# Summing the squares of r's second half on TensorE at the entries of the mixer and of the second up stage

**Trace summary.** One profiled execution on the slowest core, in us unless ns is written; L12 is line 12 of the kernel. 1 busy time (PEld: TensorE's weight loads), 2 busy tenths in 40 slices (PEclk: granted clock), 3 DMA queues, 4 the chain that ended last, 5 costly groups with the idle time before them and its releaser, 6 DMA issues.

```text
span 1070.3 us, 20128 instructions
## 1 busy us (share of the span) xinstructions
PE 1034.8 (97%) x8109; PEld 1012.3 (95%) x8109; DVE 700.2 (65%) x1053; ACT 511.2 (48%) x931; POOL 277.8 (26%) x214
## 2 busy tenths in 40 slices
PE   6999999999999999999999999999999999999796
PEld 6999999999999998888999999999999999999796
DVE  5889777776511269677695998877777741128843
ACT  5554555555412254434555645555555631226653
POOL 3114343431211142000323201443434021114311
PEclk8999999999999999999999999999999999999999
DMA  8314343335323303221234122343433542233002
GB/s 236 90 40 116 89 113 93 106 100 142 92 72 108 79 21 86 78 66 38 71 92 119 40 80 62 98 117 86 112 92 94 145 122 60 81 99 96 26 1 85
DMA packets 182679, 94.77 MB, mean 89 GB/s; under 512 B 11768, under 2 KB 180928, under 8 KB 182592
## 3 DMA queue, kind: packets, MB, share of 16 engines
q1 hardware_dynamic: 182576, 93.56, 31.7%
q10 hardware_dynamic: 16, 0.00, 0.0%
HBM read 91.15 MB, written 2.50 MB: 87 GB/s over the span
## 4 chain that ended last, share of the span: by engine, by line
PE 86%; DVE 9%; issue 2%; ACT 1%; DMA 1%; SPq 1%; POOL 1%; DVEq 0%; POOLq 0%; ACTq 0%
PE bank L1719 14%; PE bank L1721 14%; PE bank L1720 14%; PE bank L1840 10%; PE bank L1843 9%; PE bank L1842 9%; PE bank L1762 5%; PE bank L1770 2%; PE misc L1915 2%; PE misc L1840 2%; PE misc L1843 2%; PE misc L1842 2%; DVE x_lo L1171 1%; DVE w_split L1141 1%; PE misc L1990 1%
## 5 line engine op out<-in xcount | busy, mean ns | idle before, releaser
L1721 PE MATMUL bank<-h_hi,w_split 128*128 128x272 f32 x704 | 203.8, 290 | 0.0
L1719 PE MATMUL bank<-h_hi,w_split 128*128 128x272 f32 x704 | 203.0, 288 | 0.0
L1720 PE MATMUL bank<-h_lo,w_split 128*128 128x272 f32 x704 | 202.2, 287 | 0.0
L1141 DVE TENSOR_TENSOR w_split<-raw,w_split 128x1408 fp32r<-128x1408 f32 (+2 forms) x66 | 98.6, 1507 | 145.4 <-ACT w_split L676 145.4
L599 POOL TENSOR_TENSOR ssq<-ssq,sq 128x272 f32<-128x272 f32 x105 | 101.8, 970 | 233.9 <-ACT sq L681 227.7
L1720 PEld LDWEIGHTS bank<-h_lo,w_split 128*128 128x128 f32 x704 | 132.6, 188 | 0.1
L1719 PEld LDWEIGHTS bank<-h_hi,w_split 128*128 128x128 f32 x704 | 132.4, 188 | 0.1
L1840 PE MATMUL bank<-t_hi,even_blocks 128*128 128x272 f32 x432 | 126.0, 292 | 6.5 <-issue 3.7
L1721 PEld LDWEIGHTS bank<-h_hi,w_split 128*128 128x128 f32 x704 | 132.3, 188 | 0.0
L1843 PE MATMUL bank<-t_hi,even_blocks 128*128 128x272 f32 x432 | 125.6, 291 | 0.0
L1842 PE MATMUL bank<-t_lo,even_blocks 128*128 128x272 f32 x432 | 124.9, 289 | 0.0
(11 more groups left out here) (253 smaller groups left out, 2622.9 us busy)
## 6 DMA issues: line engine op xcount, KB each, us to landing
raw_up<-w_ffn_gate_up SPq DMA_DIRECT2D x88, 512.0 KB, 5.1
raw<-w_ffn_down SPq DMA_DIRECT2D x32, 704.0 KB, 4.8
raw<-w_in SPq DMA_DIRECT2D x14, 512.0 KB, 4.8
raw<-w_ple_gate SPq DMA_DIRECT2D x8, 512.0 KB, 3.8
x_tok<-x_prompt SPq DMA_DIRECT2D x4, 512.0 KB, 5.4
raw<-w_in SPq DMA_DIRECT2D x8, 256.0 KB, 3.9
raw<-w_out SPq DMA_DIRECT2D x16, 128.0 KB, 3.3
raw<-w_out SPq DMA_DIRECT2D x8, 256.0 KB, 3.6
```

Source lines behind the costliest of these rows:

```text
L1141: nc.vector.tensor_tensor(chunk_part(c, 1), chunk_raw(c), chunk_part(c, 0).bitcast(F32), ALU.subtract).then_inc(lo_made, 1)
L1719: nc.tensor.matmul(psum(u), wh, hi, start=(k == 0), stop=False)
L1720: nc.tensor.matmul(psum(u), wh, lo, start=False, stop=False)
L1721: mm = nc.tensor.matmul(psum(u), wl, hi, start=False, stop=(k == n - 1))
```

**Timings so far.**

| | before |
|---|---|
| time, median of 3 | 1073.0 us (1072.87 to 1073.85) |
| profiled execution | 1072.04 us, span 1070.3 us |
| TensorE matmul busy | 1034.8 us, 97% |
| VectorE busy | 700.2 us, 65% |
| ScalarE busy | 511.2 us, 48% |
| GpSimd busy | 277.8 us, 26% |
| GpSimd additions of squares (L599) | 105, 101.8 us |
| granted TensorE clock, mean | 0.993 |

**Reference program.**

```python
def rms_norm(x, g):
    x32 = x.astype(jnp.float32)
    y = x32 * lax.rsqrt(jnp.mean(x32 * x32, axis=-1, keepdims=True) + RMS_EPS)
    return (y * g.astype(jnp.float32)).astype(x.dtype)
...
    r = x + 0.5 * rms_norm(swiglu_ffn(rms_norm(x, norm_ffn1_pre), w_ffn1_gate_up, w_ffn1_down), norm_ffn1_post)
    z = rms_norm(r, norm_mix_pre) @ w_in
...
    r = r + rms_norm(mixed, norm_mix_post)
    r = r + 0.5 * rms_norm(swiglu_ffn(rms_norm(r, norm_ffn2_pre), w_ffn2_gate_up, w_ffn2_down), norm_ffn2_post)
```

**Patch.** In the entries of the mixer (`n0 + 3`) and of the second up stage (`n_pre`), half B's squares are summed by TensorE, one matmul with the ones for each tile, accumulated in bank 2 of `misc`. The sum of tile k - 1 is issued in front of the high products of tile k, and the last one ahead of the low products. GpSimd no longer adds these 16 squares, and the two `all_sums` fall away.

```diff
         def sum_place(n):
 
+            if n in OWN_SUMS:
+                return 2 if SUM_HALF[n] == B else 0
             return 2 * (n % 2) if SUM0["mix"] <= n < SUM0["out"] else SUM_HALF[n]
 
-        OWN_SUM = SUM0["out"] + 2
+        OWN_SUMS = (SUM0["down1"] + 3, SUM0["out"] + 2, SUM0["out"] + 3)
...
-            def last_group(s, per_half):
+            def last_group(s, per_half, own_sum=False):
                 for h in (A, B):
                     run(s, h, per_half, False)
-                    run(s + per_half, h, KD, True)
+                    if not (h == B and own_sum):
+                        run(s + per_half, h, KD, True)
                     s += per_half + KD
...
             for j, (kind, h, k) in enumerate(OUT_SQUARES):
-                if (kind, h) == ("r", A):
-                    continue
-                add(SQ0["out"] + 8 + j, ssq[:, h, :], kind == "r" and k == 0)
+                if kind == "y":
+                    add(SQ0["out"] + 8 + j, ssq[:, h, :], False)
...
             def add_square(n, k):
 
                 s = SUMMED[n] - KD + k
+                last = [m for m in range(n) if sum_place(m) == sum_place(n)]
+                if last and k == 0:
+
+                    pe.wait_ge(inverted, last[-1] + 1)
                 pe.wait_ge(squared, s + 1 - KD)
                 pe.wait_ge(summed, s)
                 nc.tensor.matmul(sum_bank(n), ones[:], sq[:, s % 2, :], start=(k == 0), stop=(k == KD - 1))\
...
+                adds = {}
+                if own_sum:
+                    adds = {k: lambda k=k: add_square(own_sum, k - 1) for k in range(1, KD + 1)}
+                    hooks_hi, second = adds, {0: adds[lead]}
                 hi_pass(units[0:2], high, h, arrived, hooks_hi, range(0, lead))
                 hi_pass(units[2:4], high, h, lambda k: None, second, range(0, lead))
-                hi_pass(units, high, h, arrived, {}, range(lead, KD))
+                hi_pass(units, high, h, arrived, {k: adds[k] for k in range(lead + 1, KD) if own_sum}, range(lead, KD))
+                if own_sum:
+                    adds[KD]()
                 between()
...
-                            first_units(units, ci, B, lead=LEAD, between=lambda: all_sums(n_pre))
+                            first_units(units, ci, B, lead=LEAD, own_sum=n_pre)
...
-                    first_units(units, 1, B, lead=LEAD, between=lambda: all_sums(n0 + 3))
+                    first_units(units, 1, B, lead=LEAD, own_sum=n0 + 3)
```

More of the change, by code:

```diff
@@ L454, in sum_place @@
         def sum_place(n):
+            if n in OWN_SUMS:
+                return 2 if SUM_HALF[n] == B else 0
             return 2 * (n % 2) if SUM0["mix"] <= n < SUM0["out"] else SUM_HALF[n]
-        OWN_SUM = SUM0["out"] + 2
+        OWN_SUMS = (SUM0["down1"] + 3, SUM0["out"] + 2, SUM0["out"] + 3)
         def sums_asked(n):
-            return n + 1 - (n > OWN_SUM)
+            return n + 1 - sum(own < n for own in OWN_SUMS)
         def sum_bank(n):
@@ L635, in _ @@
             weight_sums(0, "up1")
-            last_group(groups(SQ0["down1"], 2, DOWN_GROUPS), 2)
+            last_group(groups(SQ0["down1"], 2, DOWN_GROUPS), 2, True)
             pool.wait_ge(unit_done, U0["mix"])
@@ L683, in root @@
             def root(n, size):
-                if n == OWN_SUM:
+                if n in OWN_SUMS:
                     act.wait_ge(summed, SUMMED[n])
@@ L1772, in lo_pass, with first_units @@
                 mm.then_inc(unit_done, 1)
-            def first_units(units, ci, h, hooks_hi={}, hooks_lo={}, second={}, lead=KD, between=lambda: None):
+            def first_units(units, ci, h, hooks_hi={}, hooks_lo={}, second={}, lead=KD, between=lambda: None,
+                            own_sum=None):
                 def high(k, h):
@@ L1854, in adds @@
                         def adds(first, last, at):
-                            return {at + k - first: lambda k=k: add_square(OWN_SUM, k) for k in range(first, last)}
+                            return {at + k - first: lambda k=k: add_square(SUM0["out"] + 2, k) for k in range(first, last)}
                         hi_pass(units[0:2], high, A, lambda k: pe.wait_ge(*hi_mark(ci, A, k)),
```

**Outcome.** The kernel now needs 0.60% more time.

| | before | changed |
|---|---|---|
| time, median | 1072.87 us (5 runs, 1071.85 to 1073.85) | 1079.13 us (5 runs, 1077.87 to 1080.11) |
| ratio | | 1.0060, 95% interval 1.0049 to 1.0071 |
| profiled execution, span | 1072.04 us, 1070.3 us | 1080.11 us, 1078.3 us |

The change makes the kernel 6.3 us slower (5.3 to 7.6 us by the interval of the ratio).

The account below looks back on a forecast made before the run. The prediction took TensorE to bound the kernel, so work put on it where it does not wait is paid in full. Mixer 1.1 plus second up stage 3.5 gave 4.6 us on 1073.0: 1077.6 us, range 1075.4 to 1079.6.

Parts of the forecast that it names:

- GpSimd's relief: At both entries: 16 additions come off GpSimd, which no step there waits for.
- The size of a sum: On TensorE at both entries: one sum holds it for about 0.26 us (605.76 to 606.02).
- The mixer: Mixer's entry: three extra sums fall into waits for evacuations, four lie on the path, about 1.1 us.
- ScalarE's slack: Mixer's entry: ScalarE has slack, as its root waited 4.25 us for the sum.
- The second up stage: Second up stage's entry: next product starts about 3.5 us later through ScalarE's late root, containing 1.8 us of seven sums.
- The last square: Second up stage, half B: it waits for the sixth sum, some 7.3 us behind 611.68, and ends near 620.1.
- the root's 4.1 us: Second up stage: ScalarE's root comes near 624.4 instead of 620.33, behind 4.3 us of work after the last square.
- One reading: Second up stage before: GpSimd freed the squares' buffers during TensorE's first half, and ScalarE had finished by 615.76.
- The other side: Both entries: ScalarE's lag is hidden and VectorE evacuates sooner, taking back more than the added sums; about 1072 us.

**Why the prediction was right in its direction and its waits, and short by 1.7 us in the size of a sum.**

The change moved 16 additions of squares from GpSimd to TensorE, at the entries of the mixer and of the second up stage, and was forecast to take 1077.6 us, 4.6 us more; it took 1079.13 us, 6.3 us more (ratio 1.0060, 1.0049 to 1.0071). That lies inside the forecast range, 0.5 us below its upper end.

**Main cause.** The main cause of the slowdown is that 14 more float32 sums stand on TensorE, which hardly waits there, and each holds it for 0.46 us (three of them fall in large part into waits at the mixer). It is shown by putting seven float32 matmuls that nobody reads at each of the two entries of the kernel before, with GpSimd still adding the squares: that alone took 1076.72 us against 1072.12 us (ratio 1.0041, 1.0027 to 1.0056), and both entries' low passes came as late as with the change, to 0.02 us. The second cause is ScalarE's late root at the second up stage, 1.8 us: with the change in place and only ScalarE's two gates (activations that need a table load of their own) moved into its waits for the sums, the next product came 1.83 us sooner and the kernel took 1076.25 us against 1072.12 us (ratio 1.0036, 1.0026 to 1.0045).

**GpSimd's relief is worth nothing.** The prediction said that no step waits for GpSimd's additions at these entries. That held: 12.7 us of its busy time went and no step of TensorE came sooner by it.

**The size of a sum: the step that failed.** The prediction took 0.26 us, from a sum's start at 605.76 to the next row's at 606.02. That distance does not hold all that the sum takes; part of it shows in the rows behind. Most of both entries' errors comes from this term. The trace of the kernel before had it: in half A of the second up stage four high products and one sum repeat every 0.96 us (601.91 to 602.87), and four high products alone take 0.50 us. Seven sums moved the low pass by 3.20 us, 0.457 us each, where the prediction had 1.8 us. With fp32r matmuls in the same places it was 0.127 us each and the time did not change measurably (ratio 0.9998, 0.9988 to 1.0008), so it is the float32 type, with operands of that type, that makes the sum long, 3.6 times as long for the same 272 columns. The Trainium skill, on the page "FP8 and Floating Point Precision", section "TensorE Precision Notes", says that a true FP32 product takes 4 passes through the array; the ratio of 3.6 is near that.

**The mixer.** Forecast: three sums vanish in waits for evacuations, four cost 1.1 us (four times 0.26 us is 1.04), and ScalarE has slack. The trace shows three sums that lengthen their stretch by 0.42 us (3.13 us before, 410.03 to 413.16; 3.55 us after, 411.19 to 414.74), so most of their 1.37 us was taken up, and the net four behind them 1.74 us (7.03 us before, 413.16 to 420.19; 8.77 us after, 414.74 to 423.51). Together 2.15 us. With the mixer's part alone the kernel took 1.75 us more (ratio 1.0016). ScalarE's slack was there: its root still waited 2.48 us for the sum. The mechanism was right but for those 0.42 us. The term was half of what it is: 0.7 us of what it lacks is the size of the four sums, 0.4 us the part of the first three that the waits did not take up.

**The second up stage.** Forecast: ScalarE, with two buffers of squares that until now GpSimd freed, is tied to TensorE's sums, its root slips behind its table loads and gates, and the next product starts 3.5 us later. This is what the trace shows, with 4.54 us: the root starts 5.04 us later behind half B's first matmul (13.69 for 8.65 us), where 4.1 us were forecast, and TensorE's wait for the evacuation grew from 0.77 to 2.33 us. The last square waits for the sixth sum, as was said. That sum stands 8.28 us behind half B's first matmul, where some 7.3 us were forecast, and from the last square's end to the root there are the forecast 4.3 us; so what the root lacked is the size of the sums again. From the root's 4.1 us the prediction went to 3.5 us for the product without giving a reason. The runs show one of 0.50 us: in the kernel before, VectorE had another operation ahead of the reciprocal, and with the later root it is out of the way. That this step came out is luck. One reading was loose: three of half B's eight squares start only behind its first matmul in the kernel before too (613.83 to 615.33 us), but ScalarE was through with them by 615.76 us, as was said. With this stage's part alone the kernel took 4.54 us more (ratio 1.0039). The 4.54 us split into 3.20 us of sums, less those 0.50 us, and 1.83 us of the late root.

**The other side.** The prediction's way to a time of 1072 us was that ScalarE's lag is hidden and that VectorE evacuates sooner without GpSimd beside it. Neither came: ScalarE's lag showed in full, and TensorE's waits for the mixer's first two evacuations are 0.30 and 0.52 us (0.31 and 0.53 us before). VectorE did get faster without GpSimd beside it, four operations in 1.73 us that had taken 3.29 us, but nothing waited for them.

**Not in the prediction: the clock.** TensorE's wait of 2.33 us ahead of the next product was followed by a stretch at the lower clock level in both traces that have this wait, 12 matmuls less in 10 us or about 1.5 us, and in none of the five with a wait of 0.77 us or less. How often this happens is open. The intervals add up to 6.85 us without it and to 8.4 us with it, and the measured time, 5.3 to 7.6 us more, leaves no room for it in every execution, unless it takes the place of a fall that the kernel before has elsewhere. In the two profiled executions it did: the kernel before had one behind a later wait of 1.85 us, where the changed kernel had none.

Left unexplained is 0.16 us in half A of the second up stage, where the changed kernel waits for one more semaphore ahead of the first sum. All four kernels that have this wait take 16.49 to 16.50 us for that half and the three without it 16.33 to 16.34 us, but it was not taken away by itself.

**What to carry to other kernels.**

Work that is moved from an idle engine to the one that never waits is paid in full, so the price of the operation on the receiving engine is the first thing to get right: take it as the difference of two periods of the loop, with the operation and without, never as the distance from its record to the next. Then ask who frees the buffers of the engine that feeds it: an engine that could run ahead because a third one took its results away is slowed to the pace of the new consumer, and what it had done early, here gates and table loads, lands behind the last result and on the path. Moving such work into the new waits gives that part back, 1.8 us here.

**What the runs showed of the hardware.**

A float32 matmul of 128 by 128 weights and 272 columns stands as two records and held TensorE for 0.457 us; an fp32r matmul of the same shape is one record and held it for 0.127 us. Its records do not show that: the two are 0.39 us long each, the next row starts 0.26 us after the first, and the missing 0.2 us appears in the matmuls behind, as a row of six that starts its successor after 0.96 instead of 0.74 us. The Trainium skill, on the page "Perfetto Trace Analysis", section "Summary: the profiler window per engine type", says that the end of a TensorE record is an estimate; this agrees with it, as the durations could not be added up here.

Four operations of VectorE (128x272 float32, SCALAR_TENSOR_TENSOR) took 3.29 us while GpSimd added squares beside them and 1.73 us while it did not, in four and three kernels.

In the profiled executions TensorE's clock fell to its lower level right behind a wait of TensorE, but not behind every one: behind one of 1.85 us that ended at 87.14 us in the changed kernel and not in the kernel before, behind another of 1.85 us at 669.58 us in the kernel before and not in the changed one, and behind the 2.33 us ahead of the next product in both kernels that have that wait. Each time 67 matmuls were done in the next 10 us instead of 79, about 1.5 us. That two such falls, one in either trace, cancelled in the difference of the spans is a reason to compare intervals between two matmuls of a stage, which repeated to 0.02 us over the kernels with the same code there, and not spans. It is also a reason to count the matmuls behind a wait that a change has made longer.
